# New order of loads and of w_ada products in an eight-core transformer-layer kernel

**Trace summary.** The page is one execution under the profiler, slowest core; times in us unless marked ns, Lnnn a source line. Parts: engine busy times, 40 slices in busy tenths (PEclk is TensorE's granted clock), DMA queues, the critical chain, the costliest instruction groups (busy, mean ns, idle before and its releaser), DMA issues.

```text
span 438.1 us, 4118 instructions; the slowest of 8 cores (430.7 to 438.1 us)
## 1 busy us (share of the span) xinstructions
PE 287.9 (66%) x1520; PEld 186.8 (43%) x1520; DVE 232.6 (53%) x546; ACT 93.3 (21%) x198; POOL 78.5 (18%) x112
## 2 busy tenths in 40 slices
PE   3493399977999049999789948444544426344743
PEld 1481067876799049983587617111111101011110
DVE  2395518748665260151473369459543794444443
ACT  4452237335214000432222011011000110000002
POOL 5300001000001000000036122333332224233000
PEclk9996799998799655999995569768786668668778
DMA  7979999987179993009719999999999999999991
GB/s 191 359 253 309 290 329 313 344 284 236 52 278 286 316 350 126 0 1 308 268 60 303 337 333 346 336 344 341 342 331 324 336 340 345 337 343 342 340 335 46
DMA packets 18646, 121.10 MB, mean 276 GB/s; under 512 B 2147, under 2 KB 2659, under 8 KB 5570
## 3 DMA queue, kind: packets, MB, share of 16 engines
q0 software_dynamic: 11664, 84.14, 56.8%
q1 hardware_dynamic: 6368, 36.26, 25.6%
q10 hardware_dynamic: 594, 0.44, 0.3%
HBM read 120.57 MB, written 0.26 MB: 276 GB/s over the span
## 4 chain that ended last, share of the span: by engine, by line
DMA 50%; PE 22%; DVE 16%; issue 4%; SPq 3%; POOL 2%; ACT 2%; POOLq 0%; DVEq 0%
DMA uv_rows<-in_peer_uv,ids 33%; DMA a_raw<-in_w_ada 11%; DVE a_raw L665 5%; DMA wq_fox<-in_w_q 4%; PE ps L1094 3%; DVE uv_rows L943 3%; PE ps L1264 3%; PE ps L982 3%; PE ps L983 3%; DMA xr<-in_x_in 3%; PE ps L984 3%; POOL uv_rows L404 2%; PE ps L1178 2%; SPq L306 2%; PE ps L1117 2%
## 5 line engine op out<-in xcount | busy, mean ns | idle before, releaser
L1264 PE MATMUL ps<-uv_rows,diag 128*64 128x512 f32 x256 | 88.2, 849 | 89.1 <-DVE diag L955 89.1
L943 DVE CUSTOM_DVE_ANT_0 uv_rows<-uv_rows,ps 128x1024 f32<-128x1024 f32 x64 | 77.4, 1220 | 81.4 <-DMA uv_rows<-in_peer_uv,ids 81.3
L404 POOL DMA_INDIRECT uv_rows<-in_peer_uv,ids x64 | 60.9, 951 | 184.5 <-PE ps L1264 110.6
L1264 PEld LDWEIGHTS ps<-uv_rows,diag 128*64 128x64 f32 x256 | 23.5, 194 | 151.5 <-DVE diag L955 104.5
L665 DVE CUSTOM_DVE_ANT_0 a_raw<-a_raw,silu_row 128x1024 f32<-128x1024 f32 x48 | 56.6, 1221 | 29.7 <-DMA a_raw<-in_w_ada 29.6
L607 ACT ACTIVATE act_sb<-dots 128x4 f32<-128x4 f32 (+2 forms) x19 | 3.9, 205 | 165.6 <-DVE dots L943 165.6
L388 POOL DMA_DIRECT2D a_raw<-in_w_ada x16 | 8.5, 534 | 140.1 <-DVE mod_sum L665 90.3
L1224 PEld LDWEIGHTS ps<-h,w_pq 128*128 128x128 f32 x192 | 28.2, 239 | 1.6 <-issue 1.6
L1224 PE MATMUL ps<-h,w_pq 128*128 128x64 f32 x192 | 28.4, 323 | 0.0
L982 PE MATMUL ps<-xt_hi,qw_hi 128*128 128x512 f32 (+3 forms) x64 | 21.8, 341 | 0.0
L983 PE MATMUL ps<-xt_lo,qw_hi 128*128 128x512 f32 (+3 forms) x64 | 21.5, 335 | 0.0
(11 more groups left out here) (250 smaller groups left out, 448.2 us busy)
## 6 DMA issues: line engine op xcount, KB each, us to landing
a_raw<-in_w_ada POOLq DMA_DIRECT2D x16, 1024.0 KB, 10.4
a_raw<-in_w_ada SPq DMA_DIRECT2D x8, 1024.0 KB, 12.4
w_pq<-in_w_pq SPq DMA_DIRECT2D x4, 2048.0 KB, 18.8
wo_sb<-in_w_o SPq DMA_DIRECT2D x4, 1024.0 KB, 9.7
xr<-in_x_in SPq DMA_DIRECT2D x4, 512.0 KB, 9.4
wq_diff<-in_w_q SPq DMA_DIRECT2D x2, 1024.0 KB, 11.0
wk_diff<-in_w_k SPq DMA_DIRECT2D x2, 1024.0 KB, 19.6
wq_fox<-in_w_q SPq DMA_DIRECT2D x2, 1024.0 KB, 21.1
```

The lines of the kernel that those rows point to most:

```text
L404: pool.indirect_dma_start(uv_rows[:, n % UV_SLOTS, :], None, peer_uv, bass.IndirectOffsetOnAxis(ap=ids[:, n:n + 1], axis=0)).then_inc(uv_l ...
L943: V.tensor_tensor_reduce(uv_rows[:, slot, 0:D], uv_rows[:, slot, 0:D], ps[:, 5:7, :].rearrange("p a n -> p (a n)"), 1.0, 0.0, ALU.mult, AL ...
L1264: done = mm(ps[half * OWN:(half + 1) * OWN, 0, :], diag[:, g % DIAGS, e, :], uv_rows[:, slot, D + half * HALF:D + (half + 1) * HALF], star ...
```

**Timings so far.**

| quantity | value |
|---|---|
| median time (3 runs) | 441.02 us |
| time of the profiled execution | 439.94 us |
| its span on the slowest core, core 5 | 438.1 us (430.7 to 438.1 over the cores) |
| TensorE busy | 287.9 us (66%) |
| VectorE busy | 232.6 us (53%) |
| ScalarE, GpSimd busy | 93.3 us, 78.5 us |
| bytes moved by DMA on that core | 121.10 MB, mean 276 GB/s |
| w_ada units issued by GpSimd | 16 of 1024 KB, median 10.4 us from issue to landing |

**Computes.**

```python
mod = jax.nn.silu(c) @ w_ada[l] + b_ada[l]
sh1, sc1, gt1, sh2, sc2, gt2 = jnp.split(mod[:, None, :], 6, axis=-1)
h = rmsnorm(x, g_pre_mix[l]) * (1.0 + sc1) + sh1
y = hybrid_mixer(h, w_in[l], ...)         # 4 differential heads and 8 forgetting heads, then @ w_o
x = x + gt1 * rmsnorm(y, g_post_mix[l])
h = rmsnorm(x, g_pre_ffn[l]) * (1.0 + sc2) + sh2
y = peer_ffn(h, w_pq[l], sub_keys[l], peer_u[l], peer_v[l])   # top-16 experts of 8 heads, gathered rows
x = x + gt2 * rmsnorm(y, g_post_ffn[l])
```

**Modification.** Order of loads on SyncE's queue: all eight first units now precede `wq_diff`. Units 11 and 12 leave the ring and go to a place of their own (`a_aside`, 16 KB where `wq_diff` was), issued by SyncE once the first `qw` loop is through; the other later units keep the three-slot ring on GpSimd's queue, the first of them gated by `wk_diff` in place of `wq_fox`. `wv_diff` and `wv_fox` change places in memory, and `wv_fox` is issued after unit 12 has been used. On VectorE the products stand at other places, the low parts and the forgetting weights are made in two halves, and `forget_abs` comes before the first `qw_low` loop. On TensorE the forgetting projection comes before the query rows of group 0.

```diff
@@ -43,6 +43,7 @@
 BIAS_LOW_ROW = 64
 BIAS_ROWS = BIAS_LOW_ROW + 33
 A_SLOTS, UV_SLOTS = 3, 11
+ASIDE = [11, 12]
 ADA_UNITS = 24
 ADA1 = 8
 KB = 1024
@@ -66,6 +67,11 @@
     def after(self, ins):
         self.count(ins)
         self.wait()
+
+
+def ring_index(a):
+
+    return a - sum(a > b for b in ASIDE)
 
 
 def own_token(core, block, row):
@@ -200,9 +207,10 @@
             [(0, "gt_diff", [P, KD, TT, N_DIFF, BLK], F32), (8 * KB, "gt_fox", [P, KD, TT, FOX_HEADS, BLK], F32),
              (24 * KB, "o_raw", [P, N_DIFF, OWN], F32), (25 * KB, "o_sq", [P, N_DIFF * OWN], F32), (26 * KB, "o_rstd", [P, N_DIFF * OWN], F32),
              (27 * KB, "o_t", [P, UNITS, OWN], F32),
-             (32 * KB, "wv_diff", [P, KD, HALF], F32), (48 * KB, "wv_fox", [P, KD, HALF], F32),
+             (32 * KB, "wv_fox", [P, KD, HALF], F32), (48 * KB, "wv_diff", [P, KD, HALF], F32),
              (64 * KB, "pt_fox_hi", [P, TT, T], F32R), (72 * KB, "pt_fox_lo", [P, TT, T], F32R),
              (88 * KB, "pt_diff_hi", [P, TT, T // 2], F32R), (92 * KB, "pt_diff_lo", [P, TT, T // 2], F32R)],
+            [(32 * KB, "a_aside", [P, 2, 2 * D], F32)],
             [(80 * KB, "wo_sb", [P, UNITS, D], F32), (112 * KB, "w_pq0", [P, KD, 4, P], F32)],
             [(0, "y_sq", [P, KD, OWN], F32), (2 * KB, "y_gain", [P, HALF], F32), (4 * KB, "h2_pre", [P, KD, OWN], F32),
              (6 * KB, "h2", [P, KD, 2, OWN], F32), (10 * KB, "shift_spread", [P, KD, OWN], F32), (12 * KB, "query", [P, 2, 4 * OWN], F32),
@@ -279,6 +288,17 @@
         wq_of, wk_of = [wq_diff, wq_fox], [wk_diff, wk_fox]
         row_width = [OWN, P]
 
+        def ada_place(a):
+            return a_aside[:, ASIDE.index(a), :] if a in ASIDE else a_raw[:, ring_index(a) % A_SLOTS, :]
+
+        def ada_loaded(a):
+
+            if a in ASIDE:
+                return aside_loaded[ASIDE.index(a)], 16
+            slot, turn = ring_index(a) % A_SLOTS, ring_index(a) // A_SLOTS
+            first = -(-(ADA1 - slot) // A_SLOTS)
+            return (a_loaded[slot], 16 * (turn + 1)) if a < ADA1 else (later_loaded[slot], 16 * (turn - first + 1))
+
         def qw_bank(i):
             return 2 + i % 4
 
@@ -297,9 +317,10 @@
 
             def load_ada(a):
 
-                if a >= A_SLOTS:
-                    sp.wait_ge(ada_step, 2 * (a - A_SLOTS + 1))
-                sp.dma_start(a_raw[:, a % A_SLOTS, :], w_ada[a]).then_inc(a_loaded[a % A_SLOTS], 16)
+                if a not in ASIDE and ring_index(a) >= A_SLOTS:
+                    before = next(b for b in range(a) if b not in ASIDE and ring_index(b) == ring_index(a) - A_SLOTS)
+                    sp.wait_ge(ada_step, 2 * (before + 1))
+                sp.dma_start(ada_place(a), w_ada[a]).then_inc(ada_loaded(a)[0], 16)
 
             def load_q(g):
                 for i in range(2):
@@ -310,22 +331,21 @@
                     cols = slice(i * HALF, (i + 1) * HALF)
                     sp.dma_start(wk_of[g][:, :, cols], w_k[g, :, :, cols]).then_inc(wk_loaded[g][i], 16)
 
-            for a in range(ADA1 - 2):
+            def load_o(i):
+                sp.dma_start(wo_sb[:, 2 * i:2 * i + 2, :], w_o[:, 2 * i:2 * i + 2, :]).then_inc(wo_loaded[i], 16)
+
+            for a in range(ADA1):
                 load_ada(a)
             load_q(0)
-            for a in range(ADA1 - 2, ADA1):
-                load_ada(a)
             load_k(0)
             load_q(1)
             load_k(1)
-
             sp.wait_ge(qw_mm, KD)
+            for a in ASIDE:
+                load_ada(a)
             sp.dma_start(wv_diff[:, :, :], w_v[0]).then_inc(wv_loaded[0], 16)
+            sp.wait_ge(ada_step, 2 * (max(ASIDE) + 1))
             sp.dma_start(wv_fox[:, :, :], w_v[1]).then_inc(wv_loaded[1], 16)
-
-            def load_o(i):
-                sp.dma_start(wo_sb[:, 2 * i:2 * i + 2, :], w_o[:, 2 * i:2 * i + 2, :]).then_inc(wo_loaded[i], 16)
-
             sp.wait_ge(qw_mm, 2 * KD)
             load_o(0)
             sp.wait_ge(scores_mm, PASSES)
@@ -382,14 +402,13 @@
             nc.gpsimd.memset(q_t[:, :, :], 0.0).then_inc(consts_ready, 1)
             nc.gpsimd.memset(cum_rows[:, :], 1.0).then_inc(consts_ready, 1)
 
-            def load_later_ada(a):
-
-                pool.wait_ge(ada_step, 2 * (a - A_SLOTS + 1))
-                pool.dma_start(a_raw[:, a % A_SLOTS, :], w_ada[a]).then_inc(a2_loaded[a % A_SLOTS], 16)
-
-            pool.wait_ge(wq_loaded[1][1], 16)
             for a in range(ADA1, ADA_UNITS):
-                load_later_ada(a)
+                if a not in ASIDE:
+                    before = next(b for b in range(a) if b not in ASIDE and ring_index(b) == ring_index(a) - A_SLOTS)
+                    pool.wait_ge(ada_step, 2 * (before + 1))
+                    if a == ADA1:
+                        pool.wait_ge(wk_loaded[0][1], 16)
+                    pool.dma_start(ada_place(a), w_ada[a]).then_inc(later_loaded[ring_index(a) % A_SLOTS], 16)
 
             pool.wait_ge(y_mm, 1)
 
@@ -455,11 +474,11 @@
                 keys_high(2 * k)
                 keys_high(2 * k + 1)
                 first_mods(k)
-            for k in range(4, KD - 1):
-                first_mods(k)
+            first_mods(4)
             act.wait_ge(bias_mm, 1)
             act.activation(bias_hi[:, :], ps[:, 6, :], ACT.Copy).then_inc(bias_hi_done, 1)
-            first_mods(KD - 1)
+            for k in range(5, KD):
+                first_mods(k)
 
             def query_rows_out(g):
                 act.wait_ge(q_rows_mm, g + 1)
@@ -656,12 +675,10 @@
 
                 n = ada_n[0]
                 a = n // 2
-                slot = a % A_SLOTS
                 at = n % 2 * KD + a if a < ADA1 else n
                 if n % 2 == 0:
-                    loaded, first = (a_loaded, slot) if a < ADA1 else (a2_loaded, ADA1 + (slot - ADA1) % A_SLOTS)
-                    dve.wait_ge(loaded[slot], 16 * ((a - first) // A_SLOTS + 1))
-                tile = a_raw[:, slot, (n % 2) * D:(n % 2 + 1) * D]
+                    dve.wait_ge(*ada_loaded(a))
+                tile = ada_place(a)[:, (n % 2) * D:(n % 2 + 1) * D]
                 V.tensor_tensor_reduce(tile, tile, silu_row[:, :], 1.0, 0.0, ALU.mult, ALU.add,
                                        mod_sum[:, at // KD, at % KD:at % KD + 1]).then_inc(ada_step, 1)
                 ada_n[0] += 1
@@ -675,21 +692,29 @@
                 V.tensor_tensor(xt_lo[:, k, :], ps[:, 2 + k % 4, :], xt_hi[:, k, :].bitcast(F32), ALU.subtract).then_inc(xt_lo_done, 1)
 
             dve.wait_ge(silu_row_ready, 1)
-            for k in range(KD):
+            def forget_weights(half):
+
+                part = slice(4 * half, 4 * half + 4)
+                dve.wait_ge(mod1_ready, 8 * half + 8)
+                steps.after(V.tensor_tensor(wfl_gained[:, part, :], wfl_sb[:, part, :], mod[:, 1, part].unsqueeze(2).to_broadcast([P, 4, FOX_HEADS]), ALU.mult))
+                dve.wait_ge(wfl_clear, 1)
+                steps.after(V.tensor_copy(wfl_hi[:, part, :], wfl_gained[:, part, :]))
+                V.tensor_tensor(wfl_lo[:, part, :], wfl_gained[:, part, :], wfl_hi[:, part, :].bitcast(F32), ALU.subtract).then_inc(wfl_ready, 1)
+
+            for k in range(4):
                 ada_tiles(2)
-                if k < 4:
-                    xt_low(2 * k)
-                    xt_low(2 * k + 1)
+                xt_low(2 * k)
+                xt_low(2 * k + 1)
+            ada_tiles(2)
+            forget_weights(0)
+            ada_tiles(2)
+            dve.wait_ge(bias_hi_done, 1)
+            V.tensor_tensor(bias_lo[:, :], ps[:, 6, :], bias_hi[:, :].bitcast(F32), ALU.subtract).then_inc(bias_lo_done, 1)
             dve.wait_ge(lam_loaded, 16)
             steps.after(V.tensor_tensor(lam_prod[:, :, :], lam_row[:, 0:4:2, :], lam_row[:, 1:4:2, :], ALU.mult))
             V.tensor_reduce(lam[:, 0:2], lam_prod[:, :, :], X_AXIS, ALU.add).then_inc(lam_dots, 1)
-            dve.wait_ge(bias_hi_done, 1)
-            V.tensor_tensor(bias_lo[:, :], ps[:, 6, :], bias_hi[:, :].bitcast(F32), ALU.subtract).then_inc(bias_lo_done, 1)
-            dve.wait_ge(mod1_ready, 2 * KD)
-            steps.after(V.tensor_tensor(wfl_gained[:, :, :], wfl_sb[:, :, :], mod[:, 1, :].unsqueeze(2).to_broadcast([P, KD, FOX_HEADS]), ALU.mult))
-            dve.wait_ge(wfl_clear, 1)
-            steps.after(V.tensor_copy(wfl_hi[:, :, :], wfl_gained[:, :, :]))
-            V.tensor_tensor(wfl_lo[:, :, :], wfl_gained[:, :, :], wfl_hi[:, :, :].bitcast(F32), ALU.subtract).then_inc(wfl_ready, 1)
+            ada_tiles(4)
+            forget_weights(1)
 
             def forget_abs():
 
@@ -776,56 +801,57 @@
                     V.scalar_tensor_tensor(mod[:, o, :], mod[:, o, :], 1.0 if o == 4 else 0.0, vec[:, gain:gain + KD],
                                            ALU.add, ALU.mult).then_inc(mod_ready, 1)
 
+            forget_abs()
             for k in range(KD):
                 qw_low(0, k)
-            forget_abs()
             ada_tiles(2)
             lam_parts()
```

(41 more changed lines are left out.)

**Outcome.** The kernel now needs 7.3% less time.

The changed kernel takes 409.58 us (median of 4 runs, 407.23 to 425.12) against 440.58 us before (440.05 to 442.33). The ratio is 0.927, 95% interval 0.9228 to 0.9312. In some executions of these eight-core programs the clock of one die is lower and the time some per cent longer (the 425.12 us is one); the ratios are made without them.

What follows compares the result with a forecast made beforehand. Up to the first gather, chains through in-order VectorE were taken as the bound. Gains of 16 + 5 + 4.6 + 5, about 30 us, less 7 given back, left 23 us: 418 us forecast, range 407 to 433 us.

Steps and rivals of the forecast that it cites:

- The late wait: Late before the first gather: TensorE's 16.2 us standstill for the low parts of the forgetting probabilities disappears, worth 16 us.
- a late unit 10: Near 67 to 93 us: unit 10 starts once wk_diff has landed, removing some 5 us of VectorE idling.
- four products among the second qw loop: Second qw_low loop on VectorE: four products of about 1.15 us each leave it, worth another 4.6 us.
- The forgetting projection: Early TensorE work of about 5 us moves into the 14.1 us h_own wait; first queries gain less than 5.
- 7 us given back: Expected loss of 7 us: wq_diff some 7 us later, wk_diff sharing engines with wq_fox, units 9, 10 and 17 possibly late.
- The way to the other side: Before the first gather: delayed weights cancel the gain, VectorE still waits before unit 17; 446 us, chance of slower 0.07.

**Why the prediction was right in direction and range, and which terms missed.**

The prediction was 418 us with a range of 407 to 433 us; measured were 409.58 us. It forecast 23 us less, and 31 us were measured. The difference of 8 us is nearly all one term that the sum did not have, the clock.

**Main cause.** The low parts of the forgetting probabilities stood on VectorE behind the products of a `w_ada` unit that was 20 us in flight, and TensorE stood still 16.2 us for them and then worked at half its clock for 6.5 us more. With only the products of that unit and the one before moved behind the low parts, in the kernel before and with its loads, the time was 418.93 us against 442.24 us, ratio 0.9479. This is 23.3 us of the gain. With them moved back in the kernel after, the wait was 17.6 us again and the time 432.8 to 434.2 us.

**The late wait, 16 us gone: right.** TensorE's wait for these low parts fell from 16.2 to 0.8 us, and from 15.2 to 16.4 us to at most 0.9 us over the eight cores.

**What the prediction left out: the clock behind the wait.** Its sum counted the wait once. The 64 `wv_diff` matmuls right behind took 13.75 us at a granted clock of 0.50 before and 7.26 us at 1.00 after, 6.5 us more. Before, TensorE had been idle for 15 us with the granted clock at 0.54 in that stretch. That the idleness did it is shown by filling the wait with 74 unread matmuls: the work behind started at the same moment, took 275 ns a matmul instead of 421 ns, and the time fell from 440.54 to 433.0 us (ratio 0.9837). On core 5 another 1.5 us came ahead of the wait, where the same 114 matmuls of passes 4 to 7 took 22.8 us at 0.85 before and 21.3 us at 0.92 after; no run isolates this part. With 7.5 us for this term the forecast would have been 410.5 us.

**The middle stretch, 5 us for a late unit 10 and 4.6 us for four products among the second qw loop: too high, and the first was read from one core.** From pass 0 to pass 4 of the scores the gain grows by 7.0 us on core 5, by 5.8 us on core 2 and by only 3.8 to 3.9 us on the other six. On core 5 VectorE had stood 5.2 us for unit 10 and TensorE 3.0 us for the low parts behind it. On those six cores VectorE stood at most 1.4 us for unit 10, and TensorE did not wait on that account at all. What all eight gained is most of TensorE's wait for the low parts of the differential probabilities, 2.4 to 3.5 us before and 0.5 us after: VectorE's second `qw_low` loop, with no products in it, takes 6.9 us instead of 9.9 us on core 5.

**The forgetting projection, about 5 us hidden in an early wait, with less than 5 us net: too high.** At pass 0 1.1 us had come on core 5 and 3.9 us on the average of the eight cores (1.1 to 7.4 us). TensorE's wait for `h_own` was exchanged for 7.5 us for the low part of the bias and 2.7 to 4.6 us for the second half of the forgetting weights. On core 5 the projection between these pauses ran at a granted clock of 0.50 and ended at 52.4 us, and on core 5 and three others the first 64 query-by-key matmuls took 9.04 us (0.81 on core 5) instead of 7.41 us (1.00).

**7 us given back: near in size, for other reasons.** Of the 14.6 us of these three terms 8.1 us came on core 5 and 8.4 us on the average, 6 us less. The reasons named were a `wq_diff` some 7 us later and late units. `wq_diff` was issued at 37.5 instead of 30.2 us, but TensorE never waited for it; units still came late, 13.6 us of VectorE's waits in all, but behind the one of 3.7 us for unit 17 TensorE was held only 0.8 us, as it was with no wait for unit 17 when only the late products were moved. What was lost instead stands in the two paragraphs above. That the two nearly match is luck.

**The loads.** The whole new order on VectorE and TensorE with the old loads took 414.4 and 415.5 us. The full change would be 410 us beside these runs (0.927 of the 442.24 us measured with them), 32 us less than before. So, taken in this order, the late places carry 23 of 32 us, the rest of the new places about 4 us and the new loads about 5 us. The two extra places for units carry none: without them the time was 407.49 us, ratio 0.9258 against 0.927.

**The way to the other side** (weights late, and the same wait before unit 17 as before unit 19, 446 us) did not come: TensorE waited for no weight after 30 us, unit 17 was issued at 120.3 us, just ahead of 4 MB of w_o and w_pq, whose issues ended between 121.6 and 122.1 us, and VectorE had it at 130.4 us. Unit 19, issued 5 us behind them when it was put back into the path, took 20.09 us. At 317 GB/s, the rate in that stretch of the kernel before, 1 MB alone would need 3.3 us by my estimate. In the kernel before, in the 20 us from 135 us on, the queue with w_o and w_pq held 61.4% of the DMA engines' time and the queue with the units 37.5%. By the Trainium skill, "DMA: Bandwidth & Descriptors", section "Queues, rings and completion order", each DMA engine takes turns between the queues that have work, a packet at a time; the trace agrees in that both queues moved bytes side by side in these 20 us, 407 packets on one and 301 on the other, though the shares of time, 61 to 38, are not even.

What the chip does with the clock is also stated by the Trainium skill, "TensorE: Matmul & The Clock Gate", section "What's actually happening": the slow state is the default, and activity releases it. The traces agree: 0.50 after the wait, 1.00 when the wait is absent or filled.

**What to carry to other kernels.**

On an engine that works in order, put products that nobody needs soon behind the step on which another engine waits, and ask for each whether its data can be there by then; here it was worth 23 us, the new loads about 5. When a wait of TensorE is to be removed, price it with the clock column: the wait itself, plus what the work behind it took at the lower clock less what it takes at the full one. Read a wait on all cores before it goes into a sum: the one of 5 us for unit 10 was there on two of eight. An idle time of an engine counts only as far as the engine that ends last waits for it.

**What the runs showed of the hardware.**

- A shorter rest can cost as much as a long one. In the run with 60 filling matmuls, four cores with 1.5 to 2.2 us of rest left ran the next 64 matmuls at 275 ns each, and four with 2.5 to 3.1 us at 421 ns, as after the full 16.2 us. These are eight cores of one execution and no rule.
- In that same execution the spans of the two groups of cores lay some 15 us apart (419.5 to 422.9 and 435.3 to 437.6 us). Three parts of it can be read: the 64 matmuls at the lower clock, 6.5 us; their start, on the average 5 us earlier in the first group (154.7 to 157.1 against 159.7 to 162.4 us; unit 19 was in use at 150.1 us on core 0 and 157.2 us on core 5); and the gathers, 179.4 to 179.5 us from the first issue to the last against 183.4 to 184.1 us. Each of the pairs of cores 0-1, 2-3, 4-5 and 6-7 had one core in either group. Why was not looked into.
